# Weight splits, expert gates and zero products of the first block issued in another order and number

### Which function is being tuned?

```python
def diff_attention(q, k, v, lam, rel_bias):
...
        logits = jnp.einsum('bqhcd,bkhcd->bchqk', q_blk, k).astype(jnp.float32) * scale + bias[None, None]
        p = jax.nn.softmax(jnp.where(mask, logits, -jnp.inf), axis=-1)
        a = p[:, 0] - lam * p[:, 1]
        return jnp.einsum('bhqk,bkhd->bqhd', a.astype(v.dtype), v)
...
def hier_moe(h, w_rg, b_rg, w_re, b_re, w_eg, w_eu, w_ed):
...
    pg = jax.nn.softmax(lg, axis=-1)
    _, g_idx = lax.top_k(lg, 1)
    pg_sel = jnp.take_along_axis(pg, g_idx, axis=-1)
...
    le_sel = jnp.take_along_axis(le, g_idx[:, :, None], axis=1)[:, 0]
    top_v, top_i = lax.top_k(le_sel, TOP_K_FINE)
    pw = jax.nn.softmax(top_v, axis=-1)
    eid = g_idx * EXP_PER_GROUP + top_i
    gates = jnp.sum(jax.nn.one_hot(eid, N_EXPERTS, dtype=jnp.float32) * (pg_sel * pw)[..., None], axis=1)
...
    for e in range(N_EXPERTS):
        hid = jax.nn.silu(t @ w_eg[e]) * (t @ w_eu[e])
        out = out + gates[:, e:e + 1] * (hid @ w_ed[e])
```

### What does the change do?

In VectorE's program, splits 4, 5, 9, 11, 12 and 13 come ahead of a step that they followed, split 14 too, and split 15 comes behind the last subtractions; ScalarE's copy of unit 15 also comes behind its last copies. The products of zeros ahead of the turned tokens go from 17 to 32, those ahead of the masks from 22 to 30. The final gates of the experts are computed together with the masks and ahead of the signal `masks`, not after the first one-hot.

```diff
--- before.py
+++ after.py
@@ -757,7 +757,7 @@
             last_rows("a", ((14, 12), (15, 14)), lambda i: w.more("act_ready", 2), tile="first_tile")
 
             pe.wait_ge(sig("a_used"), NA + RING)
-            keep_clock(17, pw[:, 3, :])
+            keep_clock(32, pw[:, 3, :])
             turn_tokens(lambda t, c: h2[:, t, c, :], "h2_ready", 2)
             w.more("h2T", 4)
             w.more("router", 64)
@@ -766,7 +766,7 @@
                     last = mm(acc[:, 0, t * 36:(t + 1) * 36], h2T[:, c, t * P:(t + 1) * P], wr[:, c, :], c == 0, c == KC - 1)
             last.then_inc(sig("psum_for_dve"), 1)
 
-            keep_clock(22, pw[:, 3, :])
+            keep_clock(30, pw[:, 3, :])
             w.more("masks")
             ones = cst("mask3")[:, P:2 * P]
             mm(acc[:, 1, 0:32], cst("before"), masks[:, 0, :])
@@ -1304,12 +1304,12 @@
             split("a", 14)
             w.more("dve_result")
             act.activation(sm[:, 72:80], sm[:, 64:72], ACT.Sqrt).then_inc(sig("act_result"), 1)
-            split("a", 15)
             w.more("heads_turned", 2)
             w.more("lam")
             for h in range(NH):
                 act.activation(ah[:, 12 + h, :], pw[:, h // 2, (h % 2) * T:(h % 2 + 1) * T], ACT.Copy,
                                scale=sm[:, 93:94]).then_inc(sig("high"), 1)
+            split("a", 15)
 
             def eps_col(factor):
                 return sm[:, 169:170] if factor == 4.0 else sm[:, 168:169]
@@ -1737,14 +1737,14 @@
                 then(dve.tensor_scalar(nm_row, nm_row, -1.0, None, ALU.mult))
                 dve.sem_inc(sig("gate_rows"), 1)
 
-            for p in range(1, 4):
+            for p in range(1, 5):
                 split("a", p)
             convolution()
             w.more("mweights", 80)
             dve.tensor_tensor(sm[0:64, 88:90], lamq[0:64, 0:4:2], lamq[0:64, 1:4:2], ALU.mult).then_inc(sig("lam_prod"), 1)
+            split("a", 5)
             bias_rows()
-            for p in range(4, 7):
-                split("a", p)
+            split("a", 6)
             w.more("qk_psum")
             dve.tensor_copy(km.rearrange("p (b n) -> p b n", b=2), acc[:, 2:4, :]).then_inc(sig("km"), 1)
             dve.memset(vt1[:, :, :, P:P + 1], 1.0).then_inc(sig("vt1"), 1)
@@ -1801,8 +1801,8 @@
             for h in range(NH):
                 w.more("exponentials")
                 then(dve.tensor_tensor(mw[h], mw[h], cst("mask3"), ALU.mult))
+            split("a", 9)
             diff_weights(0)
-            split("a", 9)
             for h in range(NH):
                 w.more("pairs_ready")
                 bank = (acc[:, 2, :], acc[:, 3, :], pw[:, 2, :], pw[:, 3, :])[h]
@@ -1837,16 +1837,16 @@
             then(dve.tensor_tensor(sm[:, 56:64], rden, rden, ALU.mult))
             then(dve.tensor_tensor(sm[:, 64:72], sm[:, 64:72], sm[:, 56:64], ALU.mult))
             dve.tensor_scalar(sm[:, 64:72], sm[:, 64:72], 1.0 / P, EPS, ALU.mult, ALU.add).then_inc(sig("dve_result"), 1)
+            split("a", 11)
             diff_weights(1)
-            split("a", 11)
             w.more("act_result")
             then(dve.reciprocal(sm[:, 80:88], sm[:, 72:80]))
             then(dve.tensor_tensor(sm[:, 80:88], sm[:, 80:88], rden, ALU.mult))
             then(dve.tensor_tensor(obf, obf, bc(means), ALU.add))
             dve.tensor_tensor(obf, obf, bc(sm[:, 80:88]), ALU.mult).then_inc(sig("heads_normed"), 1)
             diff_max(2)
+            split("a", 12)
             diff_weights(2)
-            split("a", 12)
 
             def head_rstd(src, eps):
 
@@ -1878,23 +1878,23 @@
             gated((0, 1))
             diff_max(3)
             dve.sem_inc(sig("btile_used"), 1)
+            split("a", 13)
             diff_weights(3)
-            split("a", 13)
             w.more("proj_evac")
             gated((2, 3))
+            split("a", 14)
 
             w.passed("weights_turned_psum", 1)
             w.more("heads_copied", 3)
             obf2 = ob2.rearrange("p t h d -> p (t h) d")
             head_rstd(obf2, SUBLN_EPS)
-            split("a", 14)
-            split("a", 15)
             w.more("heads_turned")
             for h in range(NH):
                 if h % 2 == 0:
                     w.more("high", 2)
                 dve.scalar_tensor_tensor(al[:, 12 + h, :], pw[:, h // 2, (h % 2) * T:(h % 2 + 1) * T], sm[:, 93:94],
                                          rd[:, 12 + h, :], ALU.mult, ALU.subtract).then_inc(sig("act_ready"), 1)
+            split("a", 15)
 
             dve.memset(rt[:, 72:84], 0.0).then_inc(sig("dve_step"), 1)
             dve.memset(pos_all, 0.0).then_inc(sig("dve_step"), 1)
@@ -1971,19 +1971,6 @@
             first_max(rest, 8, top2, hot2, tie8)
             then(dve.tensor_tensor(rt[:, 82:84], top2, top1, ALU.subtract))
             dve.sem_inc(sig("dve_result"), 1)
-
-            def in_group(val, dst):
-
-                for t in range(NT):
-                    g4 = ghot[:, t, :].unsqueeze(2).broadcast_to([P, 4, 8])
-                    dve.tensor_tensor(dst[:, t, 0:32].rearrange("p (g j) -> p g j", g=4), g4,
-                                      val[:, t, :].unsqueeze(1).broadcast_to([P, 4, 8]), ALU.mult).then_inc(sig("dve_step"), 1)
-                w.more("dve_step", 2)
-
-            both = r3(240, 8)
-            then(dve.tensor_tensor(both, hot1, hot2, ALU.add))
-            in_group(both, masks)
-            dve.sem_inc(sig("masks"), 1)
             w.more("act_result", 2)
 
             then(dve.reduce_sum(rt[:, 228:230], r3(72, 4), AX))
@@ -1992,6 +1979,19 @@
             then(dve.reciprocal(rt[:, 230:232], rt[:, 230:232]))
             then(dve.tensor_tensor(rt[:, 230:232], rt[:, 230:232], rt[:, 228:230], ALU.mult))
             then(dve.tensor_tensor(rt[:, 232:234], rt[:, 230:232], rt[:, 82:84], ALU.mult))
+            both = r3(240, 8)
+            then(dve.tensor_tensor(both, hot1, hot2, ALU.add))
+            then(dve.tensor_tensor(hot1, hot1, wide(rt[:, 230:232], 8), ALU.mult))
+            then(dve.tensor_tensor(hot2, hot2, wide(rt[:, 232:234], 8), ALU.mult))
+            then(dve.tensor_tensor(hot1, hot1, hot2, ALU.add))
+            for t in range(NT):
+                g4 = ghot[:, t, :].unsqueeze(2).broadcast_to([P, 4, 8])
+                for val, dst in ((both, masks), (hot1, gate_all)):
+                    dve.tensor_tensor(dst[:, t, 0:32].rearrange("p (g j) -> p g j", g=4), g4,
+                                      val[:, t, :].unsqueeze(1).broadcast_to([P, 4, 8]), ALU.mult).then_inc(sig("dve_step"), 1)
+            w.more("dve_step", 4)
+            dve.sem_inc(sig("masks"), 1)
+
             w.more("psum_for_dve")
             for t in range(NT):
                 dve.scalar_tensor_tensor(pos_all[:, t, 0:32], masks[:, t, :], -BIG, acc[:, 1, t * 32:(t + 1) * 32], ALU.mult, ALU.add).then_inc(sig("dve_step"), 1)
@@ -2006,10 +2006,6 @@
                 dve.tensor_tensor(sel, slots, at, ALU.is_equal).then_inc(sig("sel_ready"), 1)
 
             one_hot(0)
-            then(dve.tensor_tensor(hot1, hot1, wide(rt[:, 230:232], 8), ALU.mult))
-            then(dve.tensor_tensor(hot2, hot2, wide(rt[:, 232:234], 8), ALU.mult))
-            then(dve.tensor_tensor(hot1, hot1, hot2, ALU.add))
-            in_group(hot1, gate_all)
             for r in range(1, ROUNDS):
                 dve.tensor_scalar(pos_all[:, :, r * 32:(r + 1) * 32], pos_all[:, :, 0:32], -float(r * CAP), None, ALU.add).then_inc(sig("dve_step"), 1)
                 dve.tensor_copy(gate_all[:, :, r * 32:(r + 1) * 32], gate_all[:, :, 0:32]).then_inc(sig("dve_step"), 1)
```

### Where does the old version spend its time?

How to read it: one execution, slowest core, us unless ns; L and a number is a source line. 1 busy time by engine, 2 the same in 40 slices (tenths; PEclk the granted TensorE clock), 3 DMA queues, 4 the chain that set the end, 5 groups by cost and what they waited for, 6 DMA issues and landing times.

```text
span 1858.2 us, 25529 instructions
## 1 busy us (share of the span) xinstructions
PE 1793.8 (97%) x10239; PEld 1381.3 (74%) x10239; DVE 942.3 (51%) x1190; ACT 727.6 (39%) x964; POOL 41.2 (2%) x55
## 2 busy tenths in 40 slices
PE   9988999999999899999989999989999999999997
PEld 8877444444445488888878888778888999888886
DVE  6574111111111275665767566575666554666665
ACT  5562111111111253445546344563445445544444
POOL 2000000000000000000000000000000000200000
PEclk9999999999999999999999999999999999999999
DMA  9247899999999955554335555445555544545551
GB/s 294 92 154 291 327 417 423 421 422 422 422 422 422 362 181 194 184 183 150 118 109 176 181 185 196 158 146 195 184 184 171 185 143 147 190 164 195 182 181 57
DMA packets 191202, 428.71 MB, mean 231 GB/s; under 512 B 7292, under 2 KB 145632, under 8 KB 166560
## 3 DMA queue, kind: packets, MB, share of 16 engines
q1 hardware_dynamic: 187952, 418.41, 61.8%
q0 software_dynamic: 3184, 9.36, 1.6%
HBM read 426.69 MB, written 1.05 MB: 230 GB/s over the span
## 4 chain that ended last, share of the span: by engine, by line
PE 79%; DMA 8%; DVE 7%; ACT 5%; issue 1%; SPq 0%; DVEq 0%; POOL 0%; ACTq 0%
PE pw L475 56%; PE acc L475 22%; DMA mring<-in_w_eu 7%; DVE wl L1644 1%; DMA raw<-in_w_in 1%; ACT arena L1328 1%; ACT wh L1149 1%; PE pw L814 1%; DVE x L2086 0%; ACT sm L1320 0%; ACT arena L1434 0%; DVE scr L2098 0%; DMA cB<-in_decays 0%; ACT L1179 0%; DVE scr L2154 0%
## 5 line engine op out<-in xcount | busy, mean ns | idle before, releaser
L475 PE MATMUL pw<-aa,wh 128*128 128x512 f32 (+1 forms) x2512 | 701.5, 349 | 4.9 <-DVE aa L1672 2.7
L475 PE MATMUL pw<-aa,wl 128*128 128x256 f32 x1960 | 551.5, 281 | 0.0
L1644 DVE TENSOR_TENSOR wl<-raw,wh 128x2048 fp32r<-128x2048 f32 x205 | 463.3, 2298 | 157.5 <-ACT wh L1149 156.1
L475 PEld LDWEIGHTS pw<-aa,wh 128*128 128x128 f32 x2512 | 437.0, 190 | 75.8 <-DVE wl L1644 4.2
L1149 ACT ACTIVATE wh<-raw 128x2048 fp32r<-128x2048 f32 x205 | 381.4, 1905 | 25.6 <-DMA raw<-in_w_in 7.8
L475 PEld LDWEIGHTS pw<-aa,wl 128*128 128x128 f32 x1960 | 371.9, 190 | 1.5
L475 PE MATMUL acc<-wh,aa 128*128 128x512 f32 x1088 | 352.9, 398 | 11.4 <-DVE aa L1670 4.0
L475 PE MATMUL pw<-mring,arena 128*64 128x512 f32 x1536 | 338.2, 595 | 6.8 <-DMA mring<-in_w_eu 6.0
L475 PEld LDWEIGHTS pw<-mring,arena 128*64 128x64 f32 x1536 | 108.5, 137 | 209.7 <-issue 206.2
L475 PEld LDWEIGHTS acc<-wh,aa 128*128 128x128 f32 x1088 | 207.8, 191 | 59.6 <-DVE aa L1670 4.5
L475 PE MATMUL acc<-wl,aa 128*128 128x512 f32 x544 | 214.9, 395 | 0.0
(11 more groups left out here) (400 smaller groups left out, 1298.0 us busy)
## 6 DMA issues: line engine op xcount, KB each, us to landing
raw<-in_ffn_w_in SPq DMA_DIRECT2D x88, 1024.0 KB, 5.1
mring<-in_w_eg SPq DMA_DIRECT2D x64, 1024.0 KB, 16.4
mring<-in_w_eu SPq DMA_DIRECT2D x64, 1024.0 KB, 18.3
mring<-in_w_ed SPq DMA_DIRECT2D x64, 1024.0 KB, 17.0
raw<-in_ffn_w_out SPq DMA_DIRECT2D x44, 1024.0 KB, 4.9
raw<-in_odd_w_in SPq DMA_DIRECT2D x24, 1024.0 KB, 5.2
raw<-in_w_in SPq DMA_DIRECT2D x12, 1024.0 KB, 10.4
raw<-in_even_w_in SPq DMA_DIRECT2D x11, 1024.0 KB, 5.4
```

The lines of the kernel that those rows point to most:

```text
L475: return pe.matmul(out, lhs, rhs, start=start, stop=stop, skip_group_check=True)
L1644: dve.tensor_tensor(wl[:, u % RING, :], raw[:, u % RING, :], wh[:, u % RING, :].bitcast(F32), ALU.subtract).then_inc(sig(f"{ep}_lo"), 1)
```

### What were the times without the change?

| what | before |
|---|---|
| median of 3 executions (lowest, highest) | 1857.85 us (1851.79, 1860.20) |
| the profiled execution: its own time, its span | 1860.20 us, 1858.2 us |
| granted TensorE clock, mean | 0.989 |
| busy in the span: TensorE, VectorE, ScalarE | 97%, 51%, 39% |
| chain that ended last: TensorE, DMA, VectorE, ScalarE | 79%, 8%, 7%, 5% |
| TensorE starts the mLSTM query and key products | 40.54 us |
| first expert products start | 182.80 us |

### What did the forecast say?

TensorE was taken to set the first block's end, with later stages inheriting the delay. Terms 4.8 + 2.6 + 7.7 + 3.6 + 2.9 + 2.4 = 24.0 us; forecast 1881 us, between 1871 and 1888 eight times in ten.

### Did it help?

Slower: a run takes 1.7% more time than it did.

The kernel takes 1888.11 us (median of 4 executions, 1884.62 to 1889.56) against 1854.82 us before (4 executions, 1850.98 to 1860.20). The ratio is 1.0173, 95% interval 1.0154 to 1.0192: slower by 28.6 to 35.6 us. The profiled execution has a span of 1884.3 us, 26.1 above the profiled one of before; single executions of one kernel differ by 4 to 12 us here (9 for the kernel before), so stages are compared by their start times inside the traces.

What follows compares the result with a forecast made beforehand.

Steps and rivals of the forecast that it cites:

- The direction and the sum: 24.0 us slower: Whole kernel: delays on TensorE's path add to 24.0 us; chance 0.91 of slower by over 0.5%.
- Splits 4 and 5 hold back the convolution and the bias rows: 4.8 us: Early first block: convolution about 4.0 us late, TensorE's query and key products start near 45.3 us, not 40.54: +4.8.
- Head 0: 2.6 us, heads 1 to 3 together 7.7 us: Differential attention: splits precede the heads' weights, so TensorE loses 2.6 us with head 0, 7.7 with heads 1 to 3.
- Split 15 behind the last copies and subtractions: 3.6 us: End of attention: ScalarE ends split 15 near 147.2 us, VectorE near 149.5, so the last rows start 3.6 us late.
- 32 zero products where 4.95 us were to be filled: 2.9 us: Ahead of the turned tokens: 32 zero products at 0.245 us take 7.8 us, where 4.95 were there to fill: +2.9.
- Eleven small steps ahead of the masks: 2.4 us: Masks ahead of the experts: they come behind 11 more small VectorE steps, +2.4 us, which 30 zero products do not exceed.
- Longer idle times bring one or two microseconds at the lower clock: TensorE after longer idle times: the lower clock may bring one or two more microseconds, not included in the 24.0 us sum.
- The strongest way to the other side: delays overlap and the wait for expert weights swallows the rest: Attention delays overlap, TensorE keeps full clock through longer fills, expert-weight wait swallows the rest: 1860 us; no chance of its own.

### Why was the prediction right, and which terms were too small?

The main cause, outright: VectorE does weight splits ahead of small work that TensorE is waiting for, and for most of them it must first wait for ScalarE's copy, which comes behind ScalarE's own part of that small work. TensorE stands idle for 16.2 us more up to the last rows, and its matmuls there take 7.8 us longer. With every split back in its old order and all else as after, the kernel took 1.0017 times the time of before (1.0001 to 1.0032), against 1.0173 (1.0154 to 1.0192) with the whole change. With VectorE's order left as changed and only ScalarE's copies of units 9, 11, 12 and 13 moved ahead of the exponentials, the rows of unit 12 (the first output unit) started 12.4 us earlier and the ratio was 1.0103 (1.0076 to 1.0129).

- *The direction and the sum: 24.0 us slower.* Right in direction. The first expert products start 28.1 us later in the traces, and the medians differ by 33.3 us, with an interval of 28.6 to 35.6; the measured 1888.11 us lies 0.1 us above the upper end of the range (1888) and well above the likeliest case of 1881. Counted to the first expert products, the terms measured 28.1 us, 4.1 more than their sum.
- *Splits 4 and 5 hold back the convolution and the bias rows: 4.8 us.* The mechanism was right, the term too small. The convolution began 3.3 us later (32.24 against 28.91 us; 4.0 was forecast). The query and key products started 4.1 us later (44.60 against 40.54 us), but ran at half the clock behind an idle time of 4.66 us and took 6.54 us, not 3.46. Together 7.1 us; with these two splits put back the first expert products started 7.3 us earlier.
- *Head 0: 2.6 us, heads 1 to 3 together 7.7 us.* Measured 2.7 and 9.9. Right in mechanism; heads 1 to 3 were again short by the slow matmuls behind waits of 6.17, 2.43 and 3.34 us. With zero products in all the waits, which keep the clock up and take no wait away, heads 1 to 3 came to 7.5 us, near the 7.7 forecast, and head 0 to 1.0 only: 1.7 of the 2.7 us of head 0 went with the slow clock, so that the forecast of 2.6 is so near is in part luck. With splits 9, 11, 12 and 13 put back behind the weights the rows of unit 12 started 13.4 us earlier.
- *Split 15 behind the last copies and subtractions: 3.6 us.* Measured 3.6, and the last rows themselves took 0.3 us longer. No run put split 15 back alone.
- *32 zero products where 4.95 us were to be filled: 2.9 us.* They took 7.58 us (0.237 each, not 0.245), and from the end of the last rows to the router products 2.4 us more passed. With the old counts, 17 and 22, this stretch was 2.4 us shorter.
- *Eleven small steps ahead of the masks: 2.4 us.* Measured 2.1; the 30 zero products ended before the masks were there, except in executions in which the clock fell.
- *Longer idle times bring one or two microseconds at the lower clock.* This is the step that failed in size: it was left out of the sum, and the terms that it should have raised came out 2.3 us (splits 4 and 5) and 2.2 us (heads 1 to 3) above theirs. Between the query and key products and the end of the last rows the mean granted clock fell from 0.94 to 0.86 and TensorE's busy time for the same work rose from 107.3 to 115.1 us, by 7.8. Part of it may already be in the terms above, as some of these matmuls ran slowly before too (before, the granted clock was 0.50 from 86 to 88 and from 148 to 150 us); but where TensorE had worked at full clock before, as in the query and key products, nothing was put down. With the waits filled by zero products the last rows ended 8.4 us earlier.
- *The strongest way to the other side: delays overlap and the wait for expert weights swallows the rest.* It did not happen. The last wait for expert weights ended 29 us later, as late as the first expert products had come and 0.9 us more. The ring of expert weights was full, or before all but full, when the experts began: before, DMA moved 418 GB/s from 181 to 182 us, 41 from 183 to 184 and 4 from 184 to 186, the first expert products starting at 182.80; after, 438 from 204 to 206 and 0 from 208 to 210, the products starting at 210.90. The stream starts anew only when TensorE frees a slot, from 186 us on before and from 214 us on after (66 GB/s in the first 2 us of each).

Of the difference of the medians, 28.1 us is placed by the traces; the other 5 us was not placed. In the profiled pair it is absent (the spans differ by 26.1 us), and single executions of one kernel lie 4 to 12 us apart.

The engines' queues are why the place of one instruction matters. The Trainium skill (PSUM — Partial Sum Buffer, Engine vs sequencer instructions) says that the queues of ScalarE and VectorE are strictly first in, first out. The trace agrees: with the exponentials of head 1 already done at 111.2 us, VectorE took up the weights only at 116.78, after 3.4 us more of waiting for a copy that these weights do not need, and 2.29 us of split. ScalarE came to that copy only after a load of its function table (1.28 us) and a square root (0.21 us).

### What carries over to other kernels?

Where engines work through one interleaved order, ask of each moved instruction not only what it delays on its own engine, but what it must wait for there: a split of 2.3 us ahead of the weights cost a TensorE wait of up to 6.2 us, as it had to wait for a copy issued behind the exponentials, while with the copies issued ahead of them the same place cost waits of 0 to 2.9 us. Then size the matmuls behind each new wait at the lower clock, also where none ran slowly before. Filler products should end before the wait that they fill: 15 too many in front of a 4.95 us wait were 2.4 us on the path.

### What did the runs show of the hardware that was not expected?

The granted clock fell in the routing stage in the traces of four of the runs (all splits in their old order, ScalarE's copies first, the waits filled, and the old counts of zero products), without a wait longer than 1.01 us ahead of it: with all splits back in their old order it was 0.50 from 173 to 177 us, while TensorE was busy without a pause, first with the 36-column router products, then with products of zeros. In the kernels before and after, and in the two runs with only some of the splits put back, it stayed at 1.00 through the same stage. Where it fell, the router products took up to 5.63 us, not 3.77, and the 30 zero products 8.3 to 9.3 us, not 7.1, so that they ended 0.7 to 1.7 us after the masks were ready and held up the products that use them; with the old counts the gather products took 5.26 us, not 3.63. There is one trace of each kernel, and what decides it was not tried.
